# The scan of a Mamba-2 block with y summed tokens-first and turned back by TensorE

### Which function is being tuned?

```python
a_cum = cumsum(dt * a, axis=2)
l_dec = exp(where(causal, seg, -inf))                       # within a chunk
xdt = x * dt[..., None]
cb = einsum('bclgn,bcsgn->bclsg', cm, bm)
y_diag = einsum('bclsg,bclsge,bcsgep->bclgep', cb, l_dec, xdt)
states = einsum('bclgn,bclge,bclgep->bcgepn', bm, decay_to_end, xdt)
# h carries from chunk to chunk: h = h * chunk_decay + states
y_off = einsum('bclgn,bcgepn,bclge->bclgep', cm, h_in, exp(a_cum))
y = y_diag + y_off
...
y = y + xs * d_skip[:, None]
b_out = rms_norm(y * silu(z), norm_w)
y_out = x + concatenate([a_out, b_out]) @ w_out              # then a final RMSNorm
```

### Which lines change?

The tile's y is now summed with tokens on partitions. The decayed matrix Mt is the stationary operand of the products within the tile, and the columns of C are that of the products with the state, which are now two of 512 columns. The factor exp(a_cum) then lies on partitions, one number per head: it is kept in float32 from the first phase (`ead`), and the selector products, their exponential and the loads of VA go. VectorE multiplies and adds as before, but writes the sum in bfloat16 to the on-chip memory (yb). A new step `turn` puts the skip term into R2 and adds the sum to it, turned by a product with the identity; VectorE then multiplies by silu(z). CB of tile t + 2 is made in iteration t, in the midst of `out_b`, and copied there. In VectorE's queue the gated multiply of the first half stands ahead of `add_a`, and the second sum of `add_a` stands behind the state's addition.

```diff
+        ead = sb("ead", (128, NTILES, 16), F32)
...
-            ld_rows[s].inc(nc.sync.dma_start(out=VA[s], in_=agd[0:32, tk]))
...
-            def expo(t):
-                f, r = t // 2, t % 2
-                pe.wait_ge(ld_rows[f % 2], 32 * (f // 2 + 1))
-                pe.wait_ge(sel_set, 1)
-                for b in range(2):
-                    pe.wait_ge(*read_P[b])
-                    for q in range(4):
-                        k = 4 * b + q
-                        ins = nc.tensor.matmul(P[b][:, q * 128:(q + 1) * 128], lhsT=sel[:, k * 128:(k + 1) * 128],
-                                               rhs=VA[f % 2][:, 128 * r:128 * r + 128], start=True, stop=True)
-                    E_full.inc(ins)
-                    read_P[b] = (E_ready, 2 * t + b + 1)
...
             def inner(t, g):
...
                 pe.wait_ge(*read_Y[0])
-                pe.wait_ge(sel_set, 1)
-                for q in range(4):
-                    k = 4 * g + q
-                    nc.tensor.matmul(R2[:, q * 128:(q + 1) * 128], lhsT=diagD[:, k, :], rhs=xbc[f % 2][:, k, tk], start=(q == 0), stop=False,
-                                     skip_group_check=True)
                 pe.wait_ge(M_ready, 2 * t + g + 1)
                 for q in range(8):
                     hd_ = 8 * g + q
-                    p0 = 64 * (q % 2)
-                    ins = nc.tensor.matmul(R2[p0:p0 + 64, (q // 2) * 128:(q // 2 + 1) * 128], lhsT=xtok[f % 2][:, r, hd_ * 64:(hd_ + 1) * 64],
-                                           rhs=Mt[t % 2][:, hd_ * 128:(hd_ + 1) * 128], start=False, stop=(q == 7), skip_group_check=True)
+                    ins = nc.tensor.matmul(R2[:, q * 64:(q + 1) * 64], lhsT=Mt[t % 2][:, hd_ * 128:(hd_ + 1) * 128],
+                                           rhs=xtok[f % 2][:, r, hd_ * 64:(hd_ + 1) * 64], start=True, stop=True)
                 yd_full.inc(ins)
-                read_Y[0] = (b_ready, 2 * t + g + 1)
                 pe.wait_ge(*read_Y[1])
...
-                    for q in range(4):
-                        k = 4 * g + q
-                        ins = nc.tensor.matmul(R2[:, 512 + q * 128 + tq.start:512 + q * 128 + tq.stop], lhsT=hT[:, k * 128:(k + 1) * 128],
-                                               rhs=xbc[f % 2][:, 10 + g, 128 * r + tq.start:128 * r + tq.start + w], start=True, stop=True)
+                    ins = nc.tensor.matmul(R2[tq, 512:1024], lhsT=xbc[f % 2][:, 10 + g, 128 * r + tq.start:128 * r + tq.stop],
+                                           rhs=hT[:, 512 * g:512 * g + 512], start=True, stop=True)
...
+            def turn(t, g):
+
+                f, r = t // 2, t % 2
+                tk = slice(128 * r, 128 * r + 128)
+                pe.wait_ge(diag_set, 1)
+                pe.wait_ge(ydd_ready, 2 * t + g + 1)
+                for q in range(4):
+                    k = 4 * g + q
+                    nc.tensor.matmul(R2[:, q * 128:(q + 1) * 128], lhsT=diagD[:, k, :], rhs=xbc[f % 2][:, k, tk], start=(q == 0), stop=False,
+                                     skip_group_check=True)
+                for q in range(4):
+                    ins = nc.tensor.matmul(R2[:, q * 128:(q + 1) * 128], lhsT=yb[g][:, q * 128:(q + 1) * 128], rhs=identB[:], start=False, stop=(q == 3),
+                                           skip_group_check=True)
+                yT_full.inc(ins)
+                read_Y[0] = (b_ready, 2 * t + g + 1)
...
             for t in range(35):
                 if t + 1 < 34:
-                    cb(t + 1, 0)
                     decay(t + 1, 0, 1)
...
                     decay(t + 1, 2, 1)
                     decay(t + 1, 3, 0)
+                if t < 34:
+                    turn(t, 0)
                 if 4 <= t < 32:
...
                 if t < 34:
                     inner(t, 1)
-                if t + 1 < 34:
-                    expo(t + 1)
...
+                if t < 34:
+                    turn(t, 1)
                 if t >= 1:
                     out_b(t - 1, 0)
+                if t + 2 < 34:
+                    cb(t + 2, 0)
...
-            def eexp(t):
-                for b in range(2):
-                    act.wait_ge(E_full, 2 * t + b + 1)
-                    act.wait_ge(yoe_ready, max(0, 2 * (t - 1)))
-                    E_ready.inc(nc.scalar.activation(out=Et[t % 2][:, 512 * b:512 * b + 512], in_=R0[:, b * 512:b * 512 + 512], func=AF.Exp))
...
-            def y_half(t, g):
+            def y_mid(t, g):
...
-                yoe_ready.inc(nc.vector.tensor_tensor(out=ye[g][:], in0=R2[:, 512:1024], in1=Et[t % 2][:, g * 512:(g + 1) * 512], op=ALU.mult))
+                yoe_ready.inc(nc.vector.tensor_tensor(out=v3(ye[g][:], 64), in0=v3(R2[:, 512:1024], 64), in1=E, op=ALU.mult))
...
-                ydd_ready.inc(nc.vector.tensor_tensor(out=R2[:, 0:512], in0=R2[:, 0:512], in1=ye[g][:], op=ALU.add))
-                dve.wait_ge(ydd_ready, k + 1)
+                dve.wait_ge(yT_full, max(0, k - 1))
+                ydd_ready.inc(nc.vector.tensor_tensor(out=yb[g][:], in0=R2[:, 0:512], in1=ye[g][:], op=ALU.add))
+
+            def b_half(t, g):
...
+                dve.wait_ge(yT_full, 2 * t + g + 1)
...
             for t in range(35):
-                if t + 1 < 34:
-                    cb_mask(t + 1)
                 if t < 34:
-                    y_half(t, 0)
-                if t >= 1:
-                    add_a(t - 1, 0)
+                    y_mid(t, 0)
                 if t + 1 < 34:
                     m_half(t + 1, 0)
                 if t < 34:
-                    y_half(t, 1)
+                    b_half(t, 0)
+                if t >= 1:
+                    add_a(t - 1, 0)
+                if t < 34:
+                    y_mid(t, 1)
                 if t + 1 < 34:
                     m_half(t + 1, 1)
                 if t >= 1:
-                    add_a(t - 1, 1)
                     diag(t - 1)
                 if t < 34:
                     state_add(t)
+                if t >= 1:
+                    add_a(t - 1, 1)
+                if t < 34:
+                    b_half(t, 1)
+                if t + 2 < 34:
+                    cb_mask(t + 2)
```

More of the change, by code:

```diff
@@ L155, in build_nc @@
         lnd = sb("lnd", (128, 64), F32)
-        acu = sb("acu", (128, 64), F32)
-        tot8 = sb("tot8", (128, 64), F32)
-        totq = sb("totq", (128, 64), F32)
+        ead = sb("ead", (128, NTILES, 16), F32)
         Gt = sb("Gt", (128, 64), F32)
@@ L297, in build_nc @@
         D_full = sem("D_full")
-        yo_full = sem("yo_full")
+        yT_full = sem("yT_full")
         st_full = sem("st_full")
@@ L308, in build_nc @@
         LG = [b[:, 5632:5888] for b in half]
-        VA = [b[0:32, 5888:6144] for b in half]
         Rfl = [b[:, 6144:8192] for b in half]
@@ L872, in dve_decay @@
             P = sums_ring(m)
-            nc.vector.tensor_copy(out=acu[:, 0:w], in_=P[:, 0:w])
+            acu = ead[:, 4 * m:4 * m + n, :]
+            nc.vector.tensor_copy(out=acu, in_=v3(P[:, 0:w], 16))
             if m == 8:
@@ L877, in dve_decay @@
                 nc.vector.tensor_copy(out=q4[:, :, 1, :], in_=v3(MO[:, 576:608], 16))
-            tot = (cdp[:, 4 * m:4 * m + 4, :] if m < 8 else tot8[:].rearrange("p (a h) -> p a h", h=16)[:, 0:n, :])
+            tot = (cdp[:, 4 * m:4 * m + 4, :] if m < 8 else dtr[:].rearrange("p (a h) -> p a h", h=16)[:, 0:n, :])
             dve.wait_ge(dve_own, dve_own.inc(nc.vector.tensor_copy(out=tot, in_=v3(P[:, 64:64 + w], 16))))
@@ L881, in dve_decay @@
             nc.vector.tensor_copy(out=AG4[:, 0:n, 0:32].rearrange("p a (r h) -> p a r h", h=16),
-                                  in_=v3(acu[:, 0:w], 16).unsqueeze(2).to_broadcast([128, n, 2, 16]))
+                                  in_=acu.unsqueeze(2).to_broadcast([128, n, 2, 16]))
             dve.wait_ge(lnd_ready, m + 1)
-            dve.wait_ge(dve_own, dve_own.inc(nc.vector.tensor_tensor(out=Gt[:, 0:w], in0=lnd[:, 0:w], in1=acu[:, 0:w], op=ALU.subtract)))
+            dve.wait_ge(dve_own, dve_own.inc(nc.vector.tensor_tensor(out=v3(Gt[:, 0:w], 16), in0=v3(lnd[:, 0:w], 16), in1=acu, op=ALU.subtract)))
             AG_ready.inc(nc.vector.tensor_copy(out=AG4[:, 0:n, 32:64].rearrange("p a (r h) -> p a r h", h=16),
@@ L1167, in sp_rows @@
                 sp.wait_ge(D_full, 4 * (2 * f - 2))
-                sp.wait_ge(E_full, 2 * (2 * f - 2))
             sp.wait_ge(st_ag, min(ST_AG * (m + 1), ST_AG * 8 + 48))
@@ L1181, in sp_half @@
             else:
-                sp.wait_ge(yo_full, 2 * (2 * f - 2))
+                sp.wait_ge(yT_full, 2 * (2 * f - 2))
                 sp.wait_ge(st_full, 2 * (2 * f - 2))
@@ L1354, in build_nc @@
         diagD = sb("diagD", (128, 8, 128), BF16)
-        sel = sb("sel", (32, D), BF16)
-        Et = [sb("Et%d" % i, (128, D), F32) for i in range(2)]
         Mt = [sb("Mt%d" % i, (128, 2048), BF16) for i in range(2)]
@@ L1364, in build_nc @@
         ye = [sb("ye%d" % i, (128, 512), F32) for i in range(2)]
```

(61 more changed lines are left out.)

### Where does the old version spend its time?

One profiled execution on the slowest core, in us unless ns is written; L12 is line 12 of the kernel. 1 busy time (PEld: TensorE's weight loads), 2 busy tenths in 40 slices (PEclk: granted clock), 3 DMA queues, 4 the chain that ended last, 5 costly groups with the idle time before them and its releaser, 6 DMA issues.

```text
span 1222.6 us, 23531 instructions; the slowest of 8 cores (1210.9 to 1222.6 us)
## 1 busy us (share of the span) xinstructions
PE 1125.6 (92%) x7008; PEld 572.2 (47%) x7008; DVE 869.9 (71%) x1355; ACT 721.2 (59%) x1268; POOL 444.5 (36%) x352
## 2 busy tenths in 40 slices
PE   4958999999999999999988889999999999999996
PEld 3423444444444444444455444555555555555553
DVE  2464787878878797868785468666666666667884
ACT  5344565647373645536363545777777777777763
POOL 4302321324232331323434344444444444444453
PEclk9979999999999999999998969999999999999999
DMA  9999454445546453524643787666656566555634
GB/s 242 159 192 174 137 138 152 117 151 130 170 106 176 128 145 123 134 92 101 189 89 121 187 251 154 183 147 176 176 146 177 157 184 155 169 155 166 182 122 156
DMA packets 215162, 189.78 MB, mean 155 GB/s; under 512 B 87481, under 2 KB 189453, under 8 KB 212830
## 3 DMA queue, kind: packets, MB, share of 16 engines
q1 hardware_dynamic: 198030, 171.49, 49.6%
q0 software_dynamic: 17008, 16.78, 9.3%
HBM read 114.54 MB, written 70.41 MB: 151 GB/s over the span
## 4 chain that ended last, share of the span: by engine, by line
PE 68%; DVE 9%; ACT 8%; issue 8%; DMA 4%; SPq 1%; DVEq 0%; ACTq 0%; POOL 0%; POOLq 0%
PE R L658 17%; PE MO L1562 10%; PE MO L1571 9%; PE R L1455 8%; DVE acc L969 5%; PE R L629 5%; PE R L630 4%; PE R L1476 3%; PE R L1507 2%; PE R L1521 2%; ACT raw L796 2%; DMA XF<-xp 2%; PE R L1488 2%; PE R L670 1%; ACT actb L804 1%
## 5 line engine op out<-in xcount | busy, mean ns | idle before, releaser
L969 DVE SCALAR_TENSOR_TENSOR acc<-raw,cst,acc 128x512 f32<-128x512 bf16 (+1 forms) x324 | 278.7, 865 | 72.0 <-ACT raw L796 31.2
L1104 POOL TENSOR_TENSOR aTr<-mx,ug 128x512 bf16<-128x512 f32 (+1 forms) x72 | 86.8, 1206 | 317.4 <-DVE mx L1009 317.2
L658 PE MATMUL R<-xT,Wx 128*128 128x512 bf16 (+1 forms) x864 | 194.1, 373 | 8.0 <-ACT raw L796 6.6
L1853 POOL TENSOR_TENSOR XR<-XR,nf_bc 128x1024 f32<-128x1024 f32 x34 | 80.0, 2353 | 271.6 <-ACT XR L1671 271.6
L658 PE MATMUL R<-xT,Wg 128*128 128x512 bf16 (+1 forms) x576 | 130.2, 369 | 10.4 <-DVE ug L1002 7.1
L658 PE MATMUL R<-xT,Wu 128*128 128x512 bf16 (+1 forms) x576 | 129.2, 367 | 10.9 <-DVE ug L1002 10.9
L1562 PE MATMUL MO<-Wo,aT 128*128 128x512 bf16 x544 | 131.4, 385 | 0.2 <-DVE XR L1750 0.2
L788 ACT ACTIVATE acc<-R,cst 128x512 f32<-128x512 f32 (+1 forms) x108 | 81.2, 751 | 78.3 <-PE R L658 74.9
L658 PEld LDWEIGHTS R<-xT,Wx 128*128 128x128 bf16 x864 | 80.8, 99 | 93.8 <-issue 17.0
L1571 PE MATMUL MO<-Wo,bT 128*128 128x512 bf16 x544 | 123.4, 379 | 0.6 <-DVE XR L1743 0.6
L769 ACT COPY VS<-R 128x1024 f32<-128x1024 f32 x34 | 34.2, 1013 | 143.4 <-PE R L630 143.4
(11 more groups left out here) (254 smaller groups left out, 1966.8 us busy)
## 6 DMA issues: line engine op xcount, KB each, us to landing
XF<-xp SPq DMA_DIRECT2D x32, 512.0 KB, 4.9
XR<-xp SPq DMA_DIRECT2D x32, 512.0 KB, 4.2
yp<-XR SPq DMA_DIRECT2D x32, 512.0 KB, 2.8
actd<-actb SPq DMA_DIRECT2D x96, 128.0 KB, 2.1
aT<-atd SPq DMA_DIRECT2D x17, 512.0 KB, 5.1
xtd<-xT SPq DMA_DIRECT2D x8, 1024.0 KB, 7.3
atd<-aTr SPq DMA_DIRECT2D x64, 128.0 KB, 4.1
xT<-xtd SPq DMA_DIRECT2D x8, 1024.0 KB, 5.8
```

What stands on the lines that cost most here:

```text
L658: ins = nc.tensor.matmul(P[:, 0:T], lhsT=W[:, kk, c * 128:(c + 1) * 128], rhs=X[:, kk, 0:T], start=(kk == 0), stop=(kk == 7))
L969: ins = nc.vector.scalar_tensor_tensor(out=A, in0=src, scalar=cwb[:, p, k:k + 1], in1=A, op0=ALU.mult, op1=ALU.add)
L1104: aT_ready.inc(nc.gpsimd.tensor_tensor(out=aTr[h % 4][:, 0:T], in0=mx[:, h % 2, 0:T], in1=ug[h % 2][:, 0:T], op=ALU.mult))
L1853: fin_ready.inc(nc.gpsimd.tensor_tensor(out=XR[(t - 2) % 3][:], in0=XR[(t - 2) % 3][:], in1=nf_bc[:], op=ALU.mult))
```

### What were the times without the change?

| | before |
|---|---|
| device time, median of 3 | 1224.74 us |
| span of the profiled execution (slowest core) | 1222.6 us |
| TensorE, products | 1125.6 us busy, 92% of the span |
| VectorE | 869.9 us, 71% |
| ScalarE | 721.2 us, 59% |
| GpSimd | 444.5 us, 36% |
| mean granted TensorE clock of that core | 0.977 of full speed |

### What happened to the run time?

Run time stayed within half a per cent, up by 0.3%.

The changed kernel took 1229.09 us (median of 14 runs, lowest 1227.3), the kernel before 1226.13 us in the runs beside it (median of 14, lowest 1223.23). The ratio is 1.003, 95% interval 1.0021 to 1.0039: 3 to 5 us slower.

A forecast was written before the change was run, and what follows sets the result against it. TensorE's queue was taken to set the pace: about +2 us over the 28 tiles with a gate projection and near +5 us, partly hidden, in six without, sum +6 us, giving 1230 us, range 1213 to 1243.

The forecast's parts named there:

- What bounds the middle: Middle tiles, 820 to 1000 us: TensorE, busy 178.55 of 180 us, sets the pace; a tile gains only what its queue loses.
- The price of TensorE's products: TensorE's queue per tile: selector products -0.55 us, state products -0.22, y products +0.42, turns +0.6; in all +0.25 us.
- the strongest way to the other side: Y products: if cost follows moving columns, about 0.03 us each, 0.6 us a tile less, time near 1210 us.
- The decay product that waited for CB: Decay product after the state products: starts 0.51 us after them, 0.33 their own; copying CB an iteration ahead gives back 0.18.
- The tiles without a projection: Six tiles: y products wait about 0.8 us for the gated multiply and handover; with the 0.25 near +5 us, partly hidden.

### Why the time was forecast rightly, and what in it was wrong

The forecast was 1230 us (1213 to 1243), within 2%, with a small loss; 1229.1 us was measured, 0.3% slower. The total and its sign were right by luck: two errors of opposite sign made them so. It took TensorE's work 1 us a tile too dear (0.07 us more than before, where it became 0.9 less), and the cause of the loss was not in the forecast.

**The main cause of the measured outcome: two places in the queues of the other engines.** The change makes TensorE's work shorter, and the order in which ScalarE and VectorE do theirs gave that back, and slightly more. ScalarE squares and scales an older tile (`final`) ahead of the exponentials of the decay. VectorE adds the state before the second sum of `add_a`, which empties a bank of the output projection. With both put right (ScalarE's in every iteration, VectorE's in the last ones), and everything else of the change kept, the kernel took 1205.6 us, ratio 0.9849 (0.9825 to 0.9873) to the kernel before, where the change as it was had 1.003. So the shorter work is worth at least 1.5%, and the two orders cost 1.8%, some 22 us. ScalarE's is the larger part: with it alone put right the kernel took 1215.4 us, ratio 0.9918 (0.9893 to 0.9942), 14 us less than the changed kernel; with VectorE's alone 1226.7 us, ratio 1.0005 (0.9989 to 1.0021), 3 us less. The two together give more than their sum, as in the last tiles one wait stood behind the other.

**What bounds the middle: right for the kernel before, wrong for the one after.** The forecast said that a tile gains exactly what TensorE's queue loses, as TensorE was busy 178.55 of 180 us. The queue lost 0.9 us a tile (0.75 of products, the rest a wait) and the tile 0.24. Once TensorE had room, ScalarE's order set the pace: `final` stands ahead of the exponentials, which empty the bank for the third decay product, and TensorE stood 0.63 us a tile for them. With `final` moved behind the exponentials, and nothing else, a middle tile took 14.43 instead of 14.93 us. The same move in the kernel before cost 65 us (1290.7 us, ratio 1.0534, 1.051 to 1.0559): there the selector products need the banks of the gate's projection so early that ScalarE's silu had to come first. The change removed these products, and with them the reason for the order.

**The price of TensorE's products: the step that failed.** The forecast took a product with fresh 128-wide weights at 0.07 to 0.08 us however few columns follow, so that the y products would rise by 0.42 us a tile and the turns cost 0.6; with what the selector and state products save, +0.25 us a tile. Measured: the y products cost 29 ns each, 0.46 us a tile where 0.68 stood before, the eight turns 0.44, and all the parts concerned together 0.75 us less. The 0.07 to 0.08 us were read from groups of eight and of four products that end at a change of the weights' shape; 0.10 us of each group was that change, and 55 ns a product its own cost. The change removed all six such edges of a middle tile, four around the y products and two around the selector products, which the forecast didn't see. It had named this as the strongest way to the other side (a product costs its moving columns, 1210 us). The cost came out that way and the time did not.

**The decay product that waited for CB: right.** It started 0.51 us after the state products and now does after 0.22.

**The tiles without a projection: the wait is there, its share of the loss is not shown.** The forecast gave six tiles 0.8 us each for the way from the turn over VectorE to the next y products. Such waits add up to 9.2 us over the second phase, of which 3.6 in the last six tiles. Tiles 0 to 3 lost 0.8 us in sum. With the gated multiply put ahead of the product of Mt and CB there and in tiles 32 and 33, the kernel took 1230.8 us, no less than with the change as it was. With both orders mended this way is still in the kernel, and the loss is gone.

**What was missing: the place of one sum in VectorE's queue.** In the last six tiles the second half of `out_b` reaches its bank before that sum has emptied it: 7.3 us of new waits, in stretches of up to 1.9 us. From tile 27 to the end the changed kernel took 10.8 us more than the kernel before, against 5.5 gained in the middle. The old kernel with this order in its last iterations and nothing else of the change took 1234.2 us, ratio 1.0065 (1.0038 to 1.0092), 8 us slower. In the changed kernel the order put back took 4.6 of the 10.8 us away, ScalarE's order alone 4.0, both together 11.5: there the two waits stand behind one another, and neither is the cause by itself. In the middle the sum's place costs too: with both orders mended TensorE still waits for it 24 times for up to 0.3 us, 6.5 us in all, since the sum is put ahead only in the last iterations.

The granted clock had a part in the last tiles: between 1180 and 1200 us it was 0.76 in the mean against 0.91 before, that is, more of the stretch at 1.2 GHz, and TensorE had idled 1.87 and 1.95 us just before it fell. Eight `out_a` products took 3.38 us there from start to start, and 2.79 before, where 1.73 is their time at 2.4 GHz. As an estimate from the two means over these 20 us, the lower clock cost up to 3 us more than before. With both orders mended the same distance from the end, 1138 to 1178 us, ran at 0.96 in the mean, like 1160 to 1200 us in the kernel before (0.96), where the changed kernel had 0.87. No run isolates the clock from the waits that led to it.

Not settled: how much of the 10.8 us is the lengthened way of y (over VectorE twice) in tiles 32 and 33. With both orders mended the last tiles take 100.0 us against 100.7 before, so it is at least paid for by the cheaper products.

### What carries over to other kernels?

After work is taken off the engine that bounds a loop, look through the in-order queues of the others again: here ScalarE's order was forced by a product that the change removed, and leaving it cost 14 of the 22 us on offer. Read the cost of small products from start to start, and not from a group that ends where the weights' shape changes. And check the loop's last iterations by themselves: the sum's place behind the state's addition, which costs up to 0.3 us in a tile with a full projection, cost the old kernel 8 us in the last tiles, which have a short one or none, or a second state to add.

### What did the runs show of the hardware?

**Products cost their moving columns, down to 64.** Eight products of 64 columns, each with 128 x 128 weights of its own, took 0.23 us from start to start (29 ns each), eight of 128 columns 0.44 us (55 ns), eight of 512 columns 1.73 us (216 ns), all at full clock. Their weight loads show 98 ns each and cost nothing that can be seen.

**A change of the weights' shape costs about 0.10 us.** In the changed kernel alone, the same eight y products take 0.23 us ahead of a 128\*128 product and 0.33 us ahead of a 128\*64 one:

```profile
1173.44 0.40 PE L1481 MATMUL R<-XF,Mt 128*128 128x64 bf16 x8
1173.77 0.41 PE L1491 MATMUL R<-hSb,XF 128*64 128x512 bf16 x2
1174.11 0.39 PE L1470 MATMUL R<-VS,XF 128*128 128x512 bf16 x1
```

The Trainium skill, "TensorEngine Tiling (Array Packing)", section "Key Properties", says that a change of the tiling mode makes TensorE drain. By that rule, the traces agree in that each edge costs 0.10 us in both kernels; what the time goes into they don't show. The 64-wide products themselves were cheap: eight of 128 columns took 0.34 us in the kernel before, edge included, so 0.24 without it, or 30 ns each where a 128-wide one takes 55. For the same work, exchanging the operands (128-wide weights, 64 columns) therefore won nothing but the edges.

**VectorE's product of Mt and CB takes 0.68 us alone, and up to 2 us when GpSimd is at work as it starts.** Two of it in the changed kernel, and GpSimd's timeline around them:

```profile
907.89 1.97 DVE L1723 TENSOR_TENSOR Mt<-Mt,CBm 128x1024 bf16<-128x1024 bf16 x1 [0.93 <-ACT Mt L1630]
...
914.59 0.68 DVE L1723 TENSOR_TENSOR Mt<-Mt,CBm 128x1024 bf16<-128x1024 bf16 x1
```

```profile
906.96 2.35 POOL L1844 TENSOR_TENSOR XR<-XR,nf_bc 128x1024 f32<-128x1024 f32 x1 [8.36 <-ACT XR L1654]
909.27 2.35 POOL L1808 TENSOR_TENSOR hTf<-hTf,cdp 128x1024 f32<-128x1024 f32 x1
911.58 1.90 POOL L1797 TENSOR_TENSOR xdd<-VS,wdec 128x1024 bf16<-128x1024 bf16 x1
```

The first starts inside GpSimd's run from 906.96 to 913.48, the second behind it. It is held, not slowed: it ends 0.55 us after the GpSimd instruction that was running at its start (906.96 plus 2.35 is 909.31, 907.89 plus 1.97 is 909.86), although the next GpSimd instruction has begun. In the stretch from 780 to 1080 us all 20 such cases of the changed kernel and all 20 of the kernel before end 0.54 to 0.56 us after that instruction, whether they took 1.14 or 1.97 us. The mean of this product rose from 1034 to 1362 ns with the change, as it now starts earlier in GpSimd's instruction, while the operations that read an accumulator and one tensor beside it kept their 0.68 us in the same stretch (the gated multiply 680 ns in the mean). The Trainium skill, "SBUF — State Buffer", section "Who interferes with whom", says that a VectorE instruction with two inputs in SBUF contends with a GpSimd instruction that reads it. By that rule, the trace agrees, with 0.68 against 1.97 us, and it shows how long: until the GpSimd instruction ends. This product alone takes 92.6 us of VectorE's time where it took 70.3; whether that costs the kernel anything was not tried.
